# A hybrid retention and window-attention layer on eight cores: first slots' queues reordered, 64-row products gathered

## What was changed

- The retention's score products (ret_scores) write to banks 2 and 3, those of the gates' projections, in place of banks 6 and 4.
- On TensorE a slot now projects q/k and v, then does the three groups of products over 64 rows one after the other (scores of the current keys, of the previous keys, of the retention); the projection of the retention gate follows that of the attention's q. The waits are moved to match.
- On ScalarE the copy of v stands before the exponentials, the table for Exp is loaded after the gates of each of the first twelve slots, and in slot 0 the statistics of the seventh x tile come after the gates.
- On VectorE both sums of denominators share one reciprocal, and the second half of the residual follows it in most slots. The casts of the output weights are divided over slots 0 and 1.
- On GpSimd the gates weighted by the reciprocals come before the mixing of the retention; in slot 0 the first casts of the output weights stand before both, and the scaling of the seventh x tile and the other casts behind.
- On SyncE the sixth rotary table is loaded earlier, the eighth x tile goes behind the first DMA transpose of q and k, and the loads of the seventh rotary table and the second residual tile go to the end of slot 0.
- In the preamble the v projections are cut at six chunks per pair of tiles instead of four.

```diff
-        B_SC, B_SP, B_PS = [bank[6], bank[4]], [bank[5], bank[7]], [bank[6], bank[4]]
+        B_SC, B_SP, B_PS = [bank[6], bank[4]], [bank[5], bank[7]], [bank[2], bank[3]]
...
+            def load_x_next(t):
+                if t + 7 < NT:
+                    load_x(t + 7)
+
+            def load_next(t):
+                if t + 6 < NT:
+                    load_rot(t + 6)
+                if t + 1 < NT:
+                    load_xr(t + 1)
...
             load_w(0, C_SG)
+            load_rot(5)
             turn_x(LEAD + 1)
             load_w(1, 0)
             load_x(6)
             load_w(1, 512)
             load_xr(0)
-            load_rot(5)
             for t in range(NT):
...
-                if t + 7 < NT:
-                    load_x(t + 7)
-                if t + 6 < NT:
-                    load_rot(t + 6)
-                if t + 1 < NT:
-                    load_xr(t + 1)
+                if t > 0:
+                    load_x_next(t)
+                    load_next(t)
                 if f < NT:
                     turn_qk(f)
+                if t == 0:
+                    load_x_next(t)
...
                 if t > 0:
                     store(t - 1, 1)
+                else:
+                    load_next(t)
...
             def proj_rg(t):
-                if t == 0:
-                    pe.wait_ge(a_qnT, 2)
-                if 0 < t <= TAIL:
+                if t < TAIL:
+                    pe.wait_ge(v_sT, 2 * t + 1)
+                if t == TAIL:
                     pe.wait_ge(a_gr, t)
...
             def ret_scores(t):
                 wait_qkT(pe, t)
-                pe.wait_ge(a_p, n_scores(t) + 2)
+                if t == 0:
+                    pe.wait_ge(a_qnT, 2)
+                    pe.wait_ge(a_vb, 1)
+                if 0 < t < TAIL:
+                    pe.wait_ge(a_gr, t)
+                    pe.wait_ge(a_gs, t)
+                if t >= TAIL:
+                    pe.wait_ge(a_p, n_scores(t) + 2)
...
-            project_tiles([0, 1], P_V, C_V, 512, range(0, 4), p_v)
+            project_tiles([0, 1], P_V, C_V, 512, range(0, 6), p_v)
...
                 proj_qk(f)
+                proj_v(f)
                 scores_cur(t)
-                proj_v(f)
                 if t > 0:
                     scores_prev(t)
-                proj_rg(t)
                 ret_scores(t)
                 proj_sq(f)
+                proj_rg(t)
                 ret_state(t)
...
             for t in range(NT):
                 f = t + LEAD
-                exps(t, 0)
                 if f < NT:
                     copy_v(f)
+                exps(t, 0)
...
                 if t == 0:
                     qk_norm(f)
-                    norm_stat(f + 2)
...
                 if t < TAIL:
                     gate_ret(t)
                     gate_swa(t)
-                if t == TAIL - 1:
+                if t == 0:
+                    norm_stat(f + 2)
+                if t < TAIL:
+
                     act.activation(warm[:, :], eps5[:, :], AF.Exp)
...
                 if t == 1:
-                    for n in pieces_of(1, 0) + pieces_of(1, 512):
+                    for n in pieces_of(1, 512):
                         cast(n)
...
                     scale_qk(f)
+                if t + 1 == TAIL:
                     residual(t - 1, 1)
-                denominators(t, 0)
-                denominators(t, 1)
+                denominators(t)
+                if 0 < t < TAIL - 1:
+                    residual(t - 1, 1)
...
                 mix_swa(t, 0)
                 mix_swa(t, 1)
+                if t == 0:
+                    for n in pieces_of(1, 0):
+                        cast(n)
...
-                if f + 2 < NT:
+                if t > 0 and f + 2 < NT:
                     scale_x(f + 2)
-                if t < 2:
-                    for n in pieces_of(1, 512 * t):
+                if t == 0:
+                    for n in pieces_of(1, 0):
                         cast(n)
+                gate_den(t, 0)
+                gate_den(t, 1)
                 if 0 < t < TAIL:
                     mix_ret(t)
-                gate_den(t, 0)
-                gate_den(t, 1)
                 if t == 0:
                     mix_ret(t)
+                    scale_x(f + 2)
+                    for n in pieces_of(1, 512):
+                        cast(n)
```

More of the change, by code:

```diff
@@ L549, in proj_sg @@
             def proj_sg(t):
-                if t == 0:
-                    pe.wait_ge(a_vb, 1)
-                if 0 < t <= TAIL:
+                if t < TAIL:
+                    pe.wait_ge(v_sT, 2 * t + 2)
+                if t == TAIL:
                     pe.wait_ge(a_gs, t)
@@ L692, in out_part @@
                 first, last_one = chunks in (ALL, UPPER), chunks in (ALL, LOWER)
-                if first and hf == 0 and t + 1 < TAIL:
+                if first and t + 1 < TAIL:
                     pe.wait_ge(a_p, n_scores(t + 2))
-                if first and hf == 1 and t + 1 < TAIL:
-                    pe.wait_ge(v_sT, 2 * t + 4)
                 if first and hf == 0 and TAIL <= t + 1 < NT:
@@ L757, in pe_program @@
             pe.wait_ge(a_qkT, LEAD)
-            project_tiles([0, 1], P_V, C_V, 512, range(0, 4), p_v)
+            project_tiles([0, 1], P_V, C_V, 512, range(0, 6), p_v)
             transpose_qn(0)
             pe.wait_ge(v_qn, 2)
-            project_tiles([2, 3], P_V, C_V, 512, range(0, 4), p_v)
+            project_tiles([2, 3], P_V, C_V, 512, range(0, 6), p_v)
             transpose_qn(1)
-            project_tiles([0, 1, 2, 3], P_V, C_V, 512, range(4, 6), p_v)
+            project_tiles([0, 1], P_V, C_V, 512, range(6, 8), p_v)
             transpose_qn(2)
-            project_tiles([0, 1, 2, 3], P_V, C_V, 512, range(6, 8), p_v)
+            project_tiles([2, 3], P_V, C_V, 512, range(6, 8), p_v)
             transpose_qn(3)
@@ L1134, in normalize, with denominators @@
                 ins.then_inc(v_y, 1)
-            def denominators(t, g):
-                dve.wait_ge(p_pv, 2 * t + g + 1)
+            def denominators(t):
                 if t == 0:
                     dve.wait_ge(a_es, 1)
-                out = b_pv(t)[g][:, 0:260].rearrange("p (h e) -> p h e", h=4)
                 if t > 1:
                     dve.wait_ge(g_gs, 2 * t - 2)
[L1143 to L1147, removed]
+                for g in range(2):
+                    dve.wait_ge(p_pv, 2 * t + g + 1)
+                    out = b_pv(t)[g][:, 0:260].rearrange("p (h e) -> p h e", h=4)
+                    dve.tensor_tensor(den[t % 2][:, g * 4:(g + 1) * 4], out[:, :, 64], esink[:, g * 4:(g + 1) * 4],
+                                      ALU.add).then_inc(v_den, 1)
+                dve.wait_ge(v_den, 2 * t + 2)
+                dve.reciprocal(den[t % 2][:, 8:16], den[t % 2][:, 0:8]).then_inc(v_rec, 1)
             def mix_swa(t, g):
@@ L1230, in dve_program @@
             cast(v_[1])
+            cast(v_[2])
             scale_qk(0)
             scale_qk(1)
-            cast(v_[2])
             sum_k(2)
@@ L1246, in dve_program @@
                 if t == 1:
-                    for n in pieces_of(1, 0) + pieces_of(1, 512):
+                    for n in pieces_of(1, 512):
                         cast(n)
-                if t == 0:
-                    sum_q(f)
                 if t >= TAIL:
@@ L1255, in dve_program @@
                 if t == 0:
+                    sum_q(f)
                     sum_k(f)
+                    scale_qk(f)
                 stats(t)
-                if t == 0:
-                    scale_qk(f)
                 if 0 < t < TAIL:
@@ L1330, in gate_den @@
             def gate_den(t, g):
-                pool.wait_ge(v_rec, 2 * t + g + 1)
+                pool.wait_ge(v_rec, t + 1)
                 pool.wait_ge(a_gs, t + 1)
```

## What the kernel has to compute

```python
h = rms_norm(x, norm_w)                      # x: (8, 2048, 1024) float32
rq, rk, rv, rg, sq, sk, sv, sg = split(h @ w_in)   # 256 256 512 512 512 128 128 512 columns
ro = retention(rotary(rq), rotary(rk), rv)   # 4 heads, chunks of 128, state carried
ro = group_norm(ro) * ret_norm_w * silu(rg)
so = sliding_window_attention(sq, sk, sv)    # 8 heads, 2 kv heads, window 128, QK norm,
so = so * silu(sg)                           # relative bias, sinks
out = x + concat(ro, so) @ w_out             # w_out: (1024, 1024)
```

## Baseline

| | before |
|---|---|
| median of 3 runs | 298.53 us (297.65 to 298.55) |
| profiled execution, its own time | 297.67 us |
| span of its slowest core | 296.1 us |
| TensorE busy | 265.2 us (90%) |
| VectorE, ScalarE, GpSimd busy | 184.7, 195.3, 170.8 us |
| HBM read, written | 37.14 MB, 8.39 MB |

### Its profile

The page is one execution under the profiler, slowest core; times in us unless marked ns, Lnnn a source line. Parts: engine busy times, 40 slices in busy tenths (PEclk is TensorE's granted clock), DMA queues, the critical chain, the costliest instruction groups (busy, mean ns, idle before and its releaser), DMA issues.

```text
span 296.1 us, 7126 instructions; the slowest of 8 cores (291.9 to 296.1 us)
## 1 busy us (share of the span) xinstructions
PE 265.2 (90%) x1752; PEld 130.5 (44%) x1752; DVE 184.7 (62%) x551; ACT 195.3 (66%) x380; POOL 170.8 (58%) x191
## 2 busy tenths in 40 slices
PE   0698989964679999999999999999999999898995
PEld 0633555431234545454544545353545454344352
DVE  0436986353495484747484839484757577778581
ACT  1983667729454768686867777685856659787551
POOL 2034953845673848575757575757564658645730
PEclk9999999997998999999999999999999999999999
DMA  6999999999989766878796958574543634343413
GB/s 170 281 324 315 312 306 320 242 257 243 261 139 275 194 167 153 196 147 213 138 225 138 224 115 247 102 248 112 154 131 91 129 90 119 103 161 108 125 55 142
DMA packets 62983, 55.30 MB, mean 187 GB/s; under 512 B 44288, under 2 KB 46432, under 8 KB 62944
## 3 DMA queue, kind: packets, MB, share of 16 engines
q1 hardware_dynamic: 61888, 53.80, 69.5%
q0 software_dynamic: 1056, 1.05, 2.3%
HBM read 37.14 MB, written 8.39 MB: 154 GB/s over the span
## 4 chain that ended last, share of the span: by engine, by line
PE 58%; SPq 21%; DMA 7%; ACT 4%; issue 4%; POOL 3%; DVE 1%; ACTq 0%; DVEq 0%; POOLq 0%
PE p_b L490 34%; PE p_b L715 16%; SPq L372 10%; DMA s_ys<-w_in 5%; SPq L394 3%; SPq L388 3%; PE p_b L584 2%; DMA s_mT<-s_mixed 2%; SPq L363 2%; SPq L347 1%; POOL s_Pbf L1319 1%; SPq L407 1%; PE p_b L670 1%; PE p_b L673 1%; ACT s_Pff L919 1%
## 5 line engine op out<-in xcount | busy, mean ns | idle before, releaser
L490 PE MATMUL p_b<-s_w_in_bf,s_xT 128*128 128x512 bf16 (+1 forms) x680 | 146.4, 362 | 5.6 <-DVE s_t L1049 2.6
L490 PEld LDWEIGHTS p_b<-s_w_in_bf,s_xT 128*128 128x128 bf16 x680 | 62.0, 98 | 65.9 <-issue 14.7
L715 PE MATMUL p_b<-s_w_out_bf,s_mT 128*128 128x512 bf16 x256 | 59.7, 387 | 2.7 <-DMA s_mT<-s_mixed 2.6
L1319 POOL TENSOR_TENSOR s_Pbf<-s_Pff,s_EBc 128x512 bf16<-128x512 f32 x32 | 39.9, 1267 | 22.8 <-ACT s_Pff L919 22.7
L1328 POOL TENSOR_TENSOR s_mixed<-s_ys,s_gates 128x512 bf16<-128x512 f32 x16 | 20.3, 1269 | 42.1 <-ACT s_gates L897 40.0
L919 ACT ACTIVATE s_Pff<-p_b,s_mtmp 128x512 f32<-128x512 f32 x54 | 35.4, 685 | 11.5 <-POOL s_Pbf L1319 11.0
L715 PEld LDWEIGHTS p_b<-s_w_out_bf,s_mT 128*128 128x128 bf16 x256 | 25.0, 99 | 34.3 <-issue 6.8
L1087 DVE TENSOR_TENSOR s_sT<-p_b,s_par 128x256 bf16<-128x256 f32 x32 | 12.1, 420 | 29.7 <-PE p_b L620 29.7
L1161 DVE TENSOR_TENSOR s_xr<-p_b,s_xr 128x512 f32<-128x512 f32 x32 | 22.0, 690 | 12.9 <-PE p_b L715 12.4
L919 ACT ACT_TABLE_LOAD x11 | 14.1, 1283 | 22.8 <-PE p_b L584 22.8
L1319 POOL TENSOR_TENSOR s_Pbf<-s_Pff,s_EBp 128x512 bf16<-128x512 f32 x22 | 27.9, 1288 | 0.0
(11 more groups left out here) (118 smaller groups left out, 385.4 us busy)
## 6 DMA issues: line engine op xcount, KB each, us to landing
s_xs<-x SPq DMA_DIRECT2D x16, 512.0 KB, 6.0
s_xr<-x SPq DMA_DIRECT2D x16, 512.0 KB, 5.2
out<-s_xr SPq DMA_DIRECT2D x32, 256.0 KB, 2.3
s_st<-w_in SPq DMA_DIRECT2D x8, 512.0 KB, 14.0
s_rt<-rope SPq DMA_DIRECT2D x16, 256.0 KB, 6.1
s_xr<-w_in SPq DMA_DIRECT2D x6, 512.0 KB, 14.6
s_w_out_bf<-w_in SPq DMA_DIRECT2D x4, 512.0 KB, 12.0
s_st<-w_out SPq DMA_DIRECT2D x4, 512.0 KB, 11.3
```

What stands on the lines that cost most here:

```text
L490: ins = pe.matmul(out[:, 0:n], xT[t % NXT][:, c, :], w_in_bf[:, c, c0:c0 + n], start=c == 0, stop=c == 7)
L715: ins = pe.matmul(b_out(t)[hf][:, :], mT[t % 2][:, c, :], w_out_bf[:, c, hf * 512:(hf + 1) * 512], start=first and c == chunks[0], stop=la ...
L1319: pool.tensor_tensor(Pbf[2 * g + which][:, :], p_buffer(t, which, g), EB[:, g * 4:(g + 1) * 4, :].rearrange("p h i -> p (h i)"), ALU.mult) ...
```

## Forecast, written ahead of the run

TensorE was taken to run without a gap from the second to the twelfth slot, so its own work sets a slot's length; 298.5 - 3.8 (gathered groups) - 4.5 (first slots) = 290.2 us, range 285.5 to 295.5.

## Timing with the edit

New time over old: 1.0108, so slower.

The changed kernel takes 300.60 us (median of 3 runs, 300.32 to 300.77), the kernel before 298.53: a ratio of 1.0108, interval 1.0068 to 1.0147. It is slower by 1.1%.

What follows compares the result with a forecast made beforehand.

Steps and rivals of the forecast that it cites:

- The step that failed: First slots: TensorE's 2.6 us wait for the transposed mixture should shrink as loads move behind the transposes.
- Gathering the products over 64 rows: Main loop, TensorE: three separate groups put together pay one passage of 0.1 to 0.2 us, saving 0.35 us a slot, 3.8 us.
- The 1.07 us that the forecast gave to the groups: Inside a slot: 0.32, 0.43 and 0.32 us for the three groups, of which 0.52 us is going over and back.
- The first slots: Waits of 4.7, 2.6 and 2.6 us, 9.9 us together, shrink; 4.5 counted, as casts stand ahead and queues remain full.
- The 2.6 us wait for the rotation: First slots: TensorE's wait for the rotation, whose table arrived late, should shrink as loads move behind the transposes.
- The 4.7 us wait: First slots: TensorE's wait for the normalised retention output should nearly vanish, as the seventh x tile's statistics come later on ScalarE.
- The feared cause: Output weights' casts, ahead of the sink-weighted gates on GpSimd and the next rotation on VectorE, limit the gain to 4.5 us.
- The rival named in the prediction: Casts hold both engines, 4.5 us stall in slot one, plus 0.35 us a slot; stays 298.5 us; chance within 0.3%: 0.07.

## Review

### Why the prediction was wrong

The kernel was forecast at 290.2 us, 8.3 us faster, and took 300.6, 2.1 us slower.

**The main cause.** In slot 0 the change issues the loads of the seventh rotary table and the second residual tile (768 KB) just ahead of the DMA transpose of the attention half of the first mixed tile. TensorE then waited 4.72 us for that transpose on the slowest core, where the longest such wait before was 1.05. From the first product with the output weights to the attention of slot 1 the cores took 8.5 us on the mean instead of 4.3. With only those two loads moved behind the transpose the kernel took 293.71 us, against 297.12 for the kernel before on the same chip. With the second loss below also undone it took 291.56 us, and with that one alone undone 296.75, so the place of the two loads is worth 5.2 us. The output weights were not what held these products: the last of them landed at 84.6 us on the slowest core, and TensorE went on at 91.84. With both losses undone 5.6 of the 8.3 us forecast are there (297.12 to 291.56).

**The second cause.** On GpSimd the weighting of the gates by the reciprocals went ahead of the mixing of the retention in slots 1 to 11. In slot 11 this delays the score weights of slot 12 and the first transpose of the tail. With the old order in that slot alone the time from its attention to the end of the last product fell to 46.7 us, from 49.3 on the mean; the kernel gains about 2 us by it (293.71 to 291.56, with the four runs of the faster one spread over 4 us). The prediction had no term for the tail at all; it never asked which engine bounds the slots behind the twelfth, where the waits are on GpSimd and the DMA and not on TensorE.

**The step that failed** said that the wait for the transposed mixture "should shrink as loads move behind the transposes". The two loads did move behind four transposes, but they came to stand directly ahead of the fifth. SyncE's program has one line, and the end of slot 0 is the beginning of slot 1. The transposes that the loads let pass were not the last that TensorE waited for: its two halves of products need the retention half and the attention half, and the second was overtaken. The wait went from 2.6 to 7.7 us on the slowest core. Its 2.6 us were also misread as a loss of the first slots: 0.6 of them lay in the tail.

The trace of the slowest core shows the three landing in the order of their issue: the rotary table 5.3 us behind its issue at 84.55, the residual tile 6.0 us behind 85.22, and the transpose 6.06 us behind 85.64, at 91.70. Issued ahead of the two loads, at 83.39, the transpose landed within 2.5 us. The Trainium skill (DMA: Bandwidth & Descriptors, Queues, rings and completion order) states that on each DMA engine descriptors are consumed in ring order; this trace agrees, by the order of these landings.

**What the clock added.** On the slowest core the twelve products after the wait took 4.43 us at the 1.2 GHz level, where they take 2.75 at 2.4 GHz, with a granted clock of 0.84 and then 0.50 behind the gap against 1.00 on the core with a wait of 1.14 us. The Trainium skill (TensorE: Matmul & The Clock Gate, Part 1) puts it so that the default state is throttled and activity releases the throttle; these rows agree. Six cores of eight paid this, one of eight before. But that one was the slowest core before, which took 4.44 us behind waits of 0.94 and 1.05 us; so between the slowest cores the stage grew by the wait alone, 3.67 us (6.34 to 10.01, with the wait from 1.05 to 4.72).

**The slowest core, not the mean.** Three cores escaped with waits of 1.1 to 3.1 us and finished at 290.9 to 291.6 us, faster than any core of the kernel before in its profiled execution (291.9 us at best); the others took 296.1 to 299.2. The rows of one core do not show that spread, and with the slowest core's time as the metric a wait on the DMA is priced by the unluckiest of eight.

**What was right, with its size.** Gathering the products over 64 rows was forecast to save 0.35 us a slot, 3.8 us in eleven. Four times eight products with the three groups between or behind them shrank from 8.09 to 7.68 us, or to 7.89 with a gap of 0.17 us of issue in every other slot; and the ten slots between the attentions of slots 1 and 11 from 152.9 to 150.2 us on the mean, 3.0 us on cores without a further delay in that stretch: 0.30 a slot. The 1.07 us that the forecast gave to the groups left out the way back behind the third one, 0.10 us. The Trainium skill (TensorEngine Tiling (Array Packing), Key Properties) states that changing the tiling mode drains TensorE; the rows agree, as three passages became one and 0.41 us of the stretch went with them where no gap came back.

**The first slots.** They were forecast to gain 4.5 us. Up to the first product with the output weights the stage gained 2.7 us. With the two loads out of the way the attention of slot 1 came 3.1 us earlier (87.0 us on the mean, 90.1 before, in the first comparison): the term had the right sign and was nearly half as large again as what it measured. The 2.6 us wait for the rotation fell to 1.9. The 4.7 us wait, which should have nearly vanished, became one of 3.0 for the mixed heads of slot 0. The feared cause, the casts of the output weights on GpSimd, was not it: they ended at 68.35 us, and GpSimd stood idle 2.17 us more until ScalarE had done the gates. The gates themselves come behind a table load of 1.28 us at 67.99.

**The rival named in the prediction** put the loss in those casts and in a stall of 0.35 us a slot. The casts were not what TensorE waited for, and the gaps came to 0.17 us in every other slot. The loss came from the queue and from the tail.

### What to carry to other kernels

When a load is moved in a queue that also carries transposes, write down the queue's whole order across the loop's edge and ask of each transfer who waits for what stands just behind it; moving a load past some transposes can put it just ahead of the next one that is waited for. When two operations of an engine are swapped in every slot, price the swap also in the slot where another engine becomes the bound: here it left no wait of TensorE on GpSimd in ten slots and cost about 2 us in the eleventh. And when the metric is the slowest of several cores, price a wait on the DMA by the worst core's, with the fall of TensorE's clock behind it.

### What the runs showed that was not expected

The wait was not simply a matter of bytes. On the slowest core of the changed kernel the DMA rate falls to almost nothing from about 86 to 88 us, with the two loads and the transpose already issued, and then rises to around 400 GB/s (the view of the DMA from 78 to 94 us in 40 slices of 0.4 us):

```profile
GB/s 194 180 201 198 204 288 205 210 410 236 379 208 205 121 94 117 263 259 252 176 0 0 0 61 20 36 200 292 415 430 402 277 397 256 492 328 405 415 348 471
```

A pause of the same kind (0 to 41 GB/s for about 2.7 us from 85.5 us on) stands behind the transposes in the kernel with the loads moved, where no long wait of TensorE falls into it, and a shorter one (0 to 28 GB/s from about 86.8 to 88 us) in the kernel before. What the DMA engines wait for in it stays open; no run here took it apart. That the order of the three transfers decides whether TensorE pays for it is shown by the two kernels that differ in that order alone.
